# Products of zeros on TensorE at the head of nine norms, in a two-block transformer kernel

## The chip, the cores and the metric

The kernel runs on one core of one Trainium2 chip. The metric is device microseconds of one execution of the whole program, and a version is judged by the median of several runs. The kernel before stands at 3431.86 us. Engines are named as in the profile: PE (TensorE, the matrix engine; PEld is its weight load), DVE (VectorE), ACT (ScalarE), POOL (GpSimd), SP (SyncE, which issues the transfers).

## The reference, cut to what matters

The input is 256 rows of 1024 numbers. Two blocks follow each other. The first has two layers, each of them half a feed-forward part, a mixer, and another half feed-forward part, with an RMS norm ahead of each of the six parts. The second has two layers with a layer norm ahead of the first mixer and after each mixer and feed-forward part; the last feed-forward part is a mixture of experts.

```python
def rmsnorm(x, g):
    y = xf * lax.rsqrt(jnp.mean(xf * xf, axis=-1, keepdims=True) + RMS_EPS)
    return (y * g).astype(x.dtype)

def layer_norm(x, g, b):
    mu = jnp.mean(xf, -1, keepdims=True)
    var = jnp.mean(jnp.square(xf - mu), -1, keepdims=True)
    return ((xf - mu) * lax.rsqrt(var + LN_EPS) * g + b).astype(x.dtype)

x = x + 0.5 * swiglu(rmsnorm(x, norm_w[l, 0]), w_gate, w_up, w_down)   # six rmsnorms in all
h = layer_norm(ALPHA * h + mix, ln_mix_g, ln_mix_b)                    # second block
```

The products of zeros in the change compute nothing of this.

## The kernel before, in words

The program is a row of stages, one after the other. Each stage is one block in which every engine has its own instruction list; at the end of a stage all engines meet at a barrier, and then the next stage's lists begin. Inside a stage the engines wait for each other by semaphores alone.

Nine stages begin with one of two norm classes: `Rms` six times (the four feed-forward stages of the first block, the even mixer and the odd mixer) and `LayerNorm` three times (two mixer stages and the dense feed-forward stage of the second block). I call these nine places heads and number them in order of time. In the profile their first transposes start at 22.20 (head 1), 230.77, 399.90, 598.20, 803.78 and 938.36 (head 6) for `Rms`, and at 1146.42, 1651.31 and 1864.39 (heads 7 to 9) for `LayerNorm`. Another norm, `norm_stage` ahead of the experts, has code of its own and is not touched.

A head goes like this. The rows x lie in two tiles of 128 rows (t = 0, 1) by 1024. In `Rms`, DVE and ACT each square and sum one tile (L348, L363), ACT takes the root (L366), DVE inverts it and scales both tiles (L353), counting `normed` up after each. In `LayerNorm` DVE does the statistics of both tiles (L418 to L420) and scales them (L425). PE has nothing to do until `normed` rises: its list in the stage begins with `norm.tensor`, which waits and then, in `norm_turn` (L494 to L500), transposes 8 pieces of 128 by 128 of tile 0 and 8 of tile 1 by products with the identity, all recorded at L498. They go to banks 4 to 7 of PSUM, two pieces of 256 columns in each. As soon as both halves of a piece have arrived (`packed`), ACT scales the piece into `act_high` (Rms L375; in LayerNorm into `cat`, L453, from which DVE makes `act_high`, L430), and DVE makes the rest `act_low` (L357 or L434). In `LayerNorm`, POOL waits for the last transposes and then scales and shifts the rows themselves with four operations of 128 by 1024 (L462, L465).

Then PE multiplies by the weights. Every product is done as three passes, high by high, high by low and low by high (`three_passes`, L824 to L832, all recorded at L830). The first unit of weights is taken up piece by piece: in the feed-forward stages PE waits before each of the eight pieces until its `act_low` is there (L765), makes three passes of 256 columns, and does the second half of the unit without further waits. Weights come by DMA into rings; ACT and DVE split each unit into a high and a low part (L639 and L686 in the feed-forward stages, other lines in the mixers).

`c.zeros` is a tile of 32 partitions by 512 zeros in bf16, set once at the start. Each feed-forward stage already multiplies it by itself four times (`clear`, L748) to clear four banks. Bank 3 of PSUM, `c.ps[:, 3, :]`, is not in use while a norm runs.

Of the kernel before, what the change touches and what calls it, by code (L numbers as in the profile page):

```python
# [20 lines left out]
P = 128  # L21
# [35 lines left out]
class Signal:  # L57
# [5 lines left out]
    def advance(self, n):  # L63
        self.base += n
# [267 lines left out]
class Rms:  # L332
# [47 lines left out]

    def tensor(self, pe):
        c, nc = self.c, self.c.nc
        for t in range(TT):
            pe.wait_ge(self.normed.sem, self.normed.base + t + 1)
            norm_turn(c, self, t, c.work[:, D * t:D * t + D])
# [10 lines left out]
class LayerNorm:  # L396
# [73 lines left out]

    def tensor(self, pe):
        c = self.c
        for t in range(TT):
            pe.wait_ge(self.normed.sem, self.normed.base + t + 1)
            norm_turn(c, self, t, c.x[:, t, :])

    def advance(self):
        self.summed.advance(2)
        self.rooted.advance(2)
        self.normed.advance(2)  # L480
        self.packed.advance(4)
        self.made.advance(8)
        self.high.advance(8)
        self.low.advance(8)
        self.loaded.advance(32)
        self.scaled.advance(4)


def norm_bank(c, k):
# [4 lines left out]
def norm_turn(c, norm, t, rows):  # L494

    for b in range(4):
        for k in (b, b + 4):
            last = c.nc.tensor.transpose(norm_bank(c, k)[:, P * t:P * t + P], rows[:, P * k:P * k + P], c.ident)  # L498
        if t == TT - 1:
            last.then_inc(norm.packed.sem, 1)  # L500
# [2908 lines left out]
def enter_phase(c, phase):  # L3409


    c.phase.close()
    c.phases += 1
    tensor = lambda name, dtype, *shape: c.phase.enter_context(
        c.nc.sbuf_tensor("%s_%d" % (name, c.phases), [P, *shape], dtype))[...]
    F32R = mybir.dt.float32r
    if phase != "experts":
        c.seg = tensor("seg", F32, 32, T)
    if phase == "mixer":
        c.held_high, c.held_low = tensor("held_high", F32R, KD, T), tensor("held_low", F32R, KD, T)  # L3420
        c.weight_high_more = tensor("weight_high_more", F32R, KD * GW)
        c.gates = [tensor("gate%d" % n, F32, 2, T) for n in range(4)]
        return
    c.hT = tensor("hT", F32, KD, T)
    c.ring_more = tensor("ring_more", F32, 2, KD * GW)
    c.raw = [m[:, n, :] for m in (c.ring, c.ring_more) for n in range(2)]
    if phase == "dense":
        c.hidden_high, c.hidden_low = tensor("hidden_high", F32R, 4, T), tensor("hidden_low", F32R, 4, T)
        return
    c.x_parts = tensor("x_high", F32R, TT, D), tensor("x_low", F32R, TT, D)  # L3430
    c.picks, c.given = tensor("picks", F32R, TT, EXPERTS, SLOTS), tensor("given", F32R, 2, T)
    c.slot_high, c.slot_low = tensor("slot_high", F32R, 4, SLOTS), tensor("slot_low", F32R, 4, SLOTS)
    c.y_high, c.y_low = tensor("y_high", F32R, D), tensor("y_low", F32R, D)
# [227 lines left out]
```

## Time and profile before

| | |
|---|---|
| median of 3 runs | 3431.86 us (3428.11 to 3433.73) |
| the profiled execution | 3431.72 us |
| its span, first to last instruction | 3429.9 us |
| PE busy | 3151.0 us, 92% of the span |
| PEld, DVE, ACT, POOL busy | 83%, 67%, 53%, 6% |
| mean granted clock of PE | 0.958 of full speed |

Times in the rows are microseconds from the start of the span. Busy time of PE is modelled: products are pipelined, so the time from start to start says more than the duration of one. The granted clock has two levels here, 1.00 (2.4 GHz) and 0.50 (1.2 GHz); a number between them is a mean over a stretch. The 1.8 us between the span and the execution's own time lie outside the first and last instruction.

### The profile page before, as it was taken

What the parts mean: (1) busy time and instruction counts of PE and PEld (TensorE: products, weight loads), DVE (VectorE), ACT (ScalarE), POOL (GpSimd) and SP (SyncE); (2) the same over time, 40 slices, a digit from 0 to 9 for tenths busy, and PEclk for the clock granted to TensorE, in tenths of its full rate; (3) what the DMA queues carried; (4) which work ended last, traced back from release to release, by engine and by line L of the source; (5) the groups of instructions that cost most, each with busy time, mean ns of one, the idle gap of its engine ahead of it and who ended that gap; (6) DMA issues with size and microseconds to landing.
All of it is one profiled execution on the core that took longest, in us unless ns stands there. A gap on an engine that the chain in (4) does not pass through costs nothing. (4 is left out here: it accounts for less than half of the span.)

```text
span 3429.9 us, 49788 instructions
## 1 busy us (share of the span) xinstructions
PE 3151.0 (92%) x20302; PEld 2832.8 (83%) x20302; DVE 2283.2 (67%) x2468; ACT 1823.3 (53%) x2145; POOL 206.2 (6%) x113
## 2 busy tenths in 40 slices
PE   6998799998899799889898998997999999999996
PEld 6987698987699799879797988887888888888885
DVE  3455445788744566565546466545799899899997
ACT  3444444432334355464343455652777777777775
POOL 0000000002300111010101011100000000000000
PEclk9998899999999899999899999997999999999998
DMA  4542255443245443334454433334899999999995
GB/s 156 188 185 102 74 184 200 173 176 113 77 171 189 150 140 131 124 112 159 148 184 143 151 136 123 125 134 162 304 356 358 352 351 359 355 353 354 356 355 202
DMA packets 97378, 700.17 MB, mean 204 GB/s; under 512 B 10928, under 2 KB 11440, under 8 KB 13488
## 3 DMA queue, kind: packets, MB, share of 16 engines
q1 hardware_dynamic: 97200, 697.68, 55.6%
q8 instruction: 125, 2.05, 0.2%
q14 instruction: 53, 0.43, 0.0%
HBM read 696.07 MB, written 1.05 MB: 203 GB/s over the span
## 5 line engine op out<-in xcount | busy, mean ns | idle before, releaser
L830 PE MATMUL ps<-act_high,weight_low 128*128 128x256 f32 x3104 | 887.6, 286 | 0.0
L830 PE MATMUL ps<-act_high,weight_high 128*128 128x256 f32 x2720 | 788.0, 290 | 43.3 <-DVE act_low L434 22.5
L830 PE MATMUL ps<-act_low,weight_high 128*128 128x256 f32 x2720 | 779.0, 286 | 0.0
L830 PEld LDWEIGHTS ps<-act_high,weight_low 128*128 128x128 f32 x3104 | 605.7, 195 | 0.0
L830 PEld LDWEIGHTS ps<-act_high,weight_high 128*128 128x128 f32 x2720 | 532.0, 196 | 55.2 <-issue 20.3
L830 PEld LDWEIGHTS ps<-act_low,weight_high 128*128 128x128 f32 x2720 | 532.4, 196 | 2.3 <-issue 0.2
L830 PE MATMUL ps<-weight_low,act_high 128*128 128x512 f32 (+2 forms) x1456 | 515.1, 354 | 0.0
L830 PE MATMUL ps<-weight_high,act_high 128*128 128x512 f32 (+2 forms) x1296 | 478.6, 369 | 9.8 <-DVE weight_low L2902 3.3
L830 PE MATMUL ps<-weight_high,act_low 128*128 128x512 f32 (+2 forms) x1296 | 470.2, 363 | 0.0
L686 DVE TENSOR_TENSOR weight_low<-ring,weight_high 128x2048 fp32r<-128x2048 f32 x108 | 247.4, 2291 | 250.0 <-ACT weight_high L639 249.9
L639 ACT ACTIVATE weight_high<-ring 128x2048 fp32r<-128x2048 f32 x108 | 206.6, 1914 | 351.4 <-PE ps L830 351.3
L2483 DVE TENSOR_TENSOR weight_low<-ring,weight_high 128x2048 fp32r<-128x2048 f32 x82 | 189.8, 2314 | 231.7 <-PE ps L830 149.5
L830 PEld LDWEIGHTS ps<-weight_low,act_high 128*128 128x128 f32 x1456 | 278.6, 191 | 36.0 <-issue 1.0
L830 PEld LDWEIGHTS ps<-weight_high,act_high 128*128 128x128 f32 x1296 | 248.1, 191 | 51.2 <-issue 10.6
L2902 DVE TENSOR_TENSOR weight_low<-ring,weight_high 128x1024 fp32r<-128x1024 f32 x224 | 271.9, 1224 | 23.1 <-ACT weight_high L2894 9.1
L2902 DVE TENSOR_TENSOR weight_low<-ring_more,weight_high 128x1024 fp32r<-128x1024 f32 x224 | 269.0, 1222 | 24.3 <-ACT weight_high L2894 20.7
L830 PEld LDWEIGHTS ps<-weight_high,act_low 128*128 128x128 f32 x1296 | 247.5, 191 | 38.3
L2894 ACT ACTIVATE weight_high<-ring_more 128x1024 fp32r<-128x1024 f32 x224 | 237.3, 1060 | 65.6 <-PE ps L830 65.5
L2894 ACT ACTIVATE weight_high<-ring 128x1024 fp32r<-128x1024 f32 x224 | 236.2, 1062 | 63.9 <-PE ps L830 57.5
L639 ACT ACTIVATE weight_high<-ring_more 128x2048 fp32r<-128x2048 f32 x53 | 101.5, 1916 | 155.5 <-PE ps L830 155.5
L830 PE MATMUL ps<-weight_high,hidden_high 128*128 128x512 f32 x456 | 178.3, 391 | 5.7 <-DVE weight_low L686 4.1
L830 PE MATMUL ps<-weight_high,slot_high 128*128 128x512 f32 x448 | 178.1, 398 | 3.0 <-DVE weight_low L2902 3.0
(448 smaller groups left out, 5787.1 us busy)
## 6 DMA issues: line engine op xcount, KB each, us to landing
ring<-in_l_moe_up SPq DMA_DIRECT2D x110, 1024.0 KB, 5.3
ring_more<-in_l_moe_down SPq DMA_DIRECT2D x110, 1024.0 KB, 5.1
ring<-in_l_w_in SPq DMA_DIRECT2D x90, 1024.0 KB, 4.8
vtm<-in_l_moe_gate SPq DMA_DIRECT2D x55, 1024.0 KB, 5.8
merged<-in_l_moe_gate SPq DMA_DIRECT2D x55, 1024.0 KB, 5.5
ring<-in_l_ffn_down SPq DMA_DIRECT2D x52, 1024.0 KB, 4.9
ring<-in_l_ffn_up SPq DMA_DIRECT2D x35, 1024.0 KB, 4.8
ring_more<-in_l_ffn_gate SPq DMA_DIRECT2D x32, 1024.0 KB, 4.8
```

The source lines that it names most:

```text
L639: nc.scalar.activation(highs[slot], raws[raw], ACT.Copy).then_inc(high.sem, 1)
L686: nc.vector.tensor_tensor(lows[slot], raws[raw], highs[slot].bitcast(F32), ALU.subtract).then_inc(low.sem, 1)
L830: ins = nc.tensor.matmul(out, still[a], moving[b], start=first and n == 0, stop=last and n == 2, skip_group_check=True)
L2483: nc.vector.tensor_tensor(weight_low[u % 2], raws[u % 2], weight_high[u % 3].bitcast(F32), ALU.subtract).then_inc(low.sem, 1)
L2894: self.c.nc.scalar.activation(self.half(u, h)[0], raw[:, HALF * h:HALF * h + HALF], ACT.Copy)\
L2902: self.c.nc.vector.tensor_tensor(low, raw[:, HALF * h:HALF * h + HALF], high.bitcast(F32), ALU.subtract)\
```

## The change

A new function `keep_running` issues n products of the tile of zeros with itself (32 by 128 held, 32 by 512 streamed) into bank 3. `Rms.tensor` calls it with 11, `LayerNorm.tensor` with 17, ahead of the first wait for `normed`. The products wait for nothing and signal nothing. Everything else is as before.

```diff
     def tensor(self, pe):
         c, nc = self.c, self.c.nc
+        keep_running(c, 11)
         for t in range(TT):
             pe.wait_ge(self.normed.sem, self.normed.base + t + 1)
             norm_turn(c, self, t, c.work[:, D * t:D * t + D])
@@ LayerNorm
     def tensor(self, pe):
         c = self.c
+        keep_running(c, 17)
         for t in range(TT):
             pe.wait_ge(self.normed.sem, self.normed.base + t + 1)
             norm_turn(c, self, t, c.x[:, t, :])
+def keep_running(c, n):
+    for _ in range(n):
+        c.nc.tensor.matmul(c.ps[:, 3, :], c.zeros[:, 0:P], c.zeros, start=True, stop=True)
```

## Rows read from the trace of the kernel before

**Rows 1.** The page's first part: busy time, share of the span, instructions.
```profile
PE 3151.0 (92%) x20302; PEld 2832.8 (83%) x20302; DVE 2283.2 (67%) x2468; ACT 1823.3 (53%) x2145; POOL 206.2 (6%) x113
```

**Rows 2.** Waits of PE: us in total, times, longest.
```profile
PE ps L498 <- DVE work L353: 44.2, 6, 22.2
PE ps L498 <- DVE x L425: 26.4, 3, 13.0
```

**Rows 3.** Windows from stage start to first transpose: length, busy times, PEclk, DMA.
```profile
19.49:22.20 2.71, 0.00 (x0) 0.00 (x1) 2.21 (x5) 1.45 (x3) 0.00 (x0) 1.00 1.00 423
397.20:399.90 2.70, 0.00 (x0) 0.00 (x1) 2.20 (x5) 2.48 (x4) 0.00 (x0) 1.00 0.43 115
1141.80:1146.42 4.62, 0.00 (x1) 0.00 (x1) 4.35 (x11) 1.15 (x3) 0.00 (x0) 0.50 0.79 227
1859.80:1864.39 4.59, 0.00 (x0) 0.00 (x0) 4.34 (x11) 1.14 (x3) 0.00 (x0) 0.62 0.74 220
```

**Rows 4.** Timeline of head 3, DVE, PE and ACT: start, length, instruction.
```profile
399.09 1.42 DVE L353 TENSOR_SCALAR work<-x,small 128x1024 f32<-128x1024 f32 x2
...
399.90 3.61 PE L498 MATMUL ps<-ident,work 128*128 128x128 f32 x16 [3.90 <-DVE work L353]
...
402.27 3.21 ACT L375 ACTIVATE act_high<-ps,gains_fm 128x256 fp32r<-128x256 f32 x8 [1.61 <-PE ps L498]
...
402.78 3.33 DVE L357 SCALAR_TENSOR_TENSOR act_low<-ps,gains_fm,act_high 128x256 fp32r<-128x256 f32 x8 [2.27 <-ACT act_high L375]
```

**Rows 5.** Windows of PE's transposes alone (L498), heads 2 and 6.
```profile
230.77:234.45 3.68, 3.68 (x16) 0.50 0.68 285
938.36:939.29 0.93, 0.93 (x8) 1.00 1.00 423
```

**Rows 6.** Timeline of head 6, ACT.
```profile
939.92 3.21 ACT L375 ACTIVATE act_high<-ps,gains_fm 128x256 fp32r<-128x256 f32 x8 [0.80 <-PE ps L498]
```

**Rows 7.** Windows, passes (L830) while DVE makes `act_low`: heads 2, 3, 5, 6.
```profile
234.34:237.04 2.70, 2.70 (x16) 0.66 0.00 0
403.41:406.12 2.71, 2.71 (x20) 1.00 0.27 112
807.35:810.05 2.70, 2.70 (x14) 0.58 0.05 21
941.06:943.76 2.70, 2.70 (x16) 0.69 0.58 246
```

**Rows 8.** Timeline, PE, the four products of zeros of head 3's stage.
```profile
415.36 1.03 PE L748 MATMUL ps<-zeros 32*128 32x512 bf16 x4
```

**Rows 9.** Timeline, PE, two passes in a row in heads 2 and 5.
```profile
237.14 0.28 PE L830 MATMUL ps<-act_low,weight_high 128*128 128x256 f32 x1
237.26 0.28 PE L830 MATMUL ps<-act_high,weight_low 128*128 128x256 f32 x1
...
807.91 0.41 PE L830 MATMUL ps<-act_high,weight_low 128*128 128x256 f32 x1
808.13 0.41 PE L830 MATMUL ps<-act_high,weight_high 128*128 128x256 f32 x1
```

**Rows 10.** Windows of PE around head 4, and from head 1 to 2.
```profile
38.20:229.35 191.15, 184.77 (x1297) 1.00 0.50 183
...
597.99:601.40 3.41, 3.20 (x15) 0.50 1.00 418
601.40:604.80 3.40, 3.33 (x26) 1.00 0.31 128
```

**Rows 11.** Timeline of head 1, PE.
```profile
32.02 0.58 PE L830 MATMUL ps<-act_high,weight_high 128*128 128x256 f32 x1 [6.15 <-DVE weight_low L686]
```

**Rows 12.** Timeline of head 9, POOL and DVE.
```profile
1868.06 4.86 POOL L462 TENSOR_TENSOR x<-x,rowbuf 128x1024 f32<-128x1024 f32 x2 [203.24 <-PE ps L498]
1872.86 4.90 POOL L465 TENSOR_TENSOR x<-x,rowbuf 128x1024 f32<-128x1024 f32 x2
...
1868.09 2.59 DVE L434 TENSOR_TENSOR act_low<-cat,act_high 128x256 fp32r<-128x256 f32 x1
...
1878.37 0.41 DVE L434 TENSOR_TENSOR act_low<-cat,act_high 128x256 fp32r<-128x256 f32 x1
```

## The prediction

> **What bounds the kernel now.** The first part of the page comes first: PE is busy for 3151 of 3430 us [rows 1], so a stage is as long as its products plus the places where PE has none. Then the waits of PE by whom it waited for: the longest is the wait of the first transposes for the scaled rows, 44.2 us in the six `Rms` heads (22.2 of it the start of the program) and 26.4 us in the three `LayerNorm` heads [rows 2]. DVE and ACT work through these waits [rows 3], and the change takes nothing from that work. So the waits themselves cannot shrink; what can is what comes behind them, by the clock. The windows of the transposes show it: 16 take 3.68 us at 0.50, the 1.2 GHz level, in head 2, while the first eight of head 6, at 1.00, take 0.93 [rows 5]. PE had been idle before each of them, 3.90 us in head 3 [rows 4], and came back to half clock.
>
> **What is added.** 11 products six times and 17 three times, each of 512 columns, with its weight load. The kernel's own four products of zeros take 1.03 us [rows 8]. A pass lasts 0.28 us but the next starts 0.12 later [rows 9], so 0.16 of the 1.03 is tail, and one product costs 0.22 at full clock: 2.4 us for 11, 3.7 for 17. At half clock none stands in the trace. Below it cannot be under 0.22; above, a pass of 256 columns starts every 0.22 us at half [rows 9], twice that is 0.43 for 512. I take 0.43, since passes and transposes both slow by nearly two: 4.7 us for 11, 7.3 for 17.
>
> From the start of a stage to its first transpose there are 2.7 us in an `Rms` head and 4.6 in a `LayerNorm` head [rows 3]. At full clock the products therefore end before the rows are there and cost nothing; at half they end 2.0 and 2.7 us late. Nothing else is queued behind them but the transposes, and no other engine reads bank 3. The products bring no DMA and move no step on another queue.
>
> **What the clock gives back, heads 2 to 6.** With PE idle only the 1.2 us between the last product and the stage's start (3.90 less 2.70 in head 3 [rows 3, 4]; 1.7 in heads 2 and 4) and otherwise busy, I take the clock to stay at full. First gain: ACT's first evacuation starts 2.37 us after the first transpose in head 3 [rows 4], 1.56 in head 6, where only the later transposes were at half [rows 5, 6]. ACT needs ten transposes; at 0.93 for eight they take 1.16, and 0.2 for latency makes 1.36. That is 1.0 us earlier in each of heads 2 to 5 and 0.2 in head 6: 4.2 us. DVE's eight operations of 3.33 us follow 0.5 behind ACT [rows 4] and set PE's pace whatever its clock, so no more is to be had in heads 3 and 4. Second gain: in heads 2, 5 and 6 PE was still at half while DVE made `act_low`, and had 16, 14 and 16 passes in that time against 20 in head 3 [rows 7]. At 0.12 a pass the lag is 0.5, 0.7 and 0.5 us: 1.7 us, which a full clock saves. Both gains reach the end, because PE then runs its units without a break (head 1 to 2: 184.8 busy of 191.2 us [rows 10]) and ACT and DVE are shifted with it. Together 5.9 us. Off this I take 0.5, an estimate, for a fall that comes in spite of the products in heads 2 and 4, whose gap is half a microsecond longer.
>
> That transposes hold the clock as products do is read from head 4: 15 of them and nothing else, 3.20 us busy of 3.41 at half, and the next stretch is at full [rows 10]. The Trainium skill says otherwise, on the page "TensorE: Matmul & The Clock Gate", Part 4: PE-mode transpose: "HAM K=8/8 doesn't engage" for transposes, that is, they do not count as work for the clock. The trace disagrees in the head just named; what the rule would make of the time is rival D.
>
> **Head 1** starts cold: PE has done nothing yet, and the clock's record begins only with the full stretch from 38.20 [rows 10]; the 1.00 that the window of head 1 prints is no record. I take half. The 11 products would end at 4.7 us plus a start of 0.1, against 2.71 [rows 3]: up to 2.1 us late. If the clock rises under them, they end earlier and the transposes run at full, down to no loss. Everything behind waits: ACT's evacuation, then its splitting of the first weights, then `weight_low`, for which PE stood 6.15 us [rows 11]. Nothing covers the delay. I take 0.9, in the middle.
>
> **Heads 7 to 9.** Head 7 begins at half and head 9 falls during the wait (0.50 and 0.62 over it [rows 3]), because PE idles several us before the stage starts. There 17 products that begin or soon go on at half and speed up under way end about 1.2 us late; the transposes at full then give back 1.0. Bounds: 1.0 won, 2.7 lost each. Head 8 has a short gap before it and should win 1.0 at the first evacuation. But behind these heads stands another wait: POOL starts its four row operations, 9.8 us, when the transposes end, and while they run DVE's pieces take 2.59 us instead of 0.41 [rows 12]. Earlier transposes also start POOL earlier, with fewer pieces made before it; PE waits for those pieces, and its clock falls again there. So little of the 1.0 gets through, 0.3 in head 8. Heads 7 and 9 I put at 0.2 lost and 0.1 lost: 0.0 for the three.
>
> **Sum.** 5.9 − 0.5 − 0.9 + 0.0 = 4.5 us off the profiled execution's own 3431.7 (span 3429.9 and 1.8 around it), which is the median of the runs within 0.2: 3427.2, 0.13% faster. A measurement of this kernel can tell about 0.2%, 6.9 us, from no change, so the likeliest verdict is no difference.
>
> **Rivals.**
> A, slower: products of 32 rows of zeros do not hold the clock. PE falls as before, and the products themselves run at half on the way of the transposes. For: no stretch of the trace has such products alone. Against: four of them stand in the full-clock stretch after head 1 [rows 8, 10] with no fall. In an `Rms` head that falls f us after the stage's start the products end at 4.8 − f, so it decides where f is under 2.1. Price: head 1 2.1, heads 7 and 9 2.7 each, head 8 0.6, and 0.3 in the mean for heads 2 to 6, 1.5: 9.6 us, 3441.
>
> B, faster than I say: no loss in head 1 (0), no fall in heads 2 and 4, and each `LayerNorm` head brings its whole 1.0. 5.9 + 3.0 = 8.9 us, 3422.8. For: in heads 7 to 9 DVE's last piece is tied to POOL's end, and that comes 1.8 us earlier with fast transposes. Against: the cold start of heads 1 and 7.
>
> C, the gain is hidden: heads 2 to 6 end where they did, because a later wait of the stage (for weights, or the mixers' DVE chains) takes up the microsecond. For: PE still waits for others inside the mixers. Against: those waits follow from PE's own products. Only the loss of head 1 is left: 3432.6.
>
> D, the page's rule: transposes uncounted, the clock falls under them and the first passes run at half. The 1.7 us are not regained and heads 3 and 4 lose 0.7 each as head 5 did: 4.5 − 3.1 = 1.4 us, 3430.3. Against it stands head 4 [rows 10].
>
> **How the numbers follow.** Forecast (gain between 2 and 7.5 us) 0.53, A 0.12, B 0.20, C 0.12, D 0.03. Faster by over 0.2% needs under 3425.0: B and 0.06 of the forecast's upper end, 0.26. Slower, over 3438.7: A and 0.01, 0.13. The rest, 0.61, is no difference. The range reaches to B with head 8's POOL gain on top, 3421.5, and past C to half the price of head 1 and heads 7 and 9 going wrong, 3434; it leaves out A and a little beyond B, under 0.2.
>
> **What would show it.** Right: in heads 2 to 6 the clock stands at 1.00 from the stage's start to the first passes, 16 transposes take about 1.9 us, ACT's first evacuation comes 1.4 us after the first transpose, and 20 passes fit beside `act_low`; the first transposes of heads 1, 7 and 9 come one to two us later after the stage's start than before. Wrong: products of zeros 0.43 apart in heads 2 to 6 and transposes behind schedule (A); heads shorter, but the next waits longer by as much (C); half clock at the first passes after fast transposes (D).

## The result

The change made the kernel slower: 3440.72 us in the median of nine runs (3436.06 to 3442.03) against 3431.86 before, ratio 1.0024 with a 95% interval of 1.0014 to 1.0034, some 8 us. The prediction said 3427.2. Rival A, to which I gave 0.12, said 3441.

The profiled execution is the fastest of the nine: 3436.06 us, span 3434.3. Its page first (busy time, share of the span, instructions), beside [rows 1]:

```profile
PE 3184.6 (93%) x20419; PEld 2842.6 (83%) x20419; DVE 2283.4 (66%) x2468; ACT 1822.6 (53%) x2145; POOL 206.2 (6%) x113
```

PE is busy for 33.6 us more and its weight loads (PEld) for 9.8, and 117 products more are there; DVE, ACT and POOL hardly moved. Then windows of PE in the changed kernel (length, busy and count, granted clock, DMA): head 3's products and what follows them, head 6's transposes, and the products of heads 7 and 9. They answer to [rows 3, 5].

```profile
398.42:400.95 2.53, 2.53 (x11) 1.00 0.44 87
400.95:404.36 3.41, 3.29 (x17) 0.50 1.00 423
938.74:940.70 1.96, 1.96 (x16) 1.00 0.97 410
1141.46:1148.80 7.34, 7.34 (x18) 0.50 0.69 285
1861.24:1868.01 6.77, 6.77 (x18) 0.55 0.79 283
```

In head 3 PE multiplied zeros without a break for 2.53 us at full clock, and at the end of it the clock fell to half all the same: before, with PE idle, it fell 2.8 us after the stage's start, now 2.6. In head 7 PE was busy for 7.34 us at half and the clock did not rise. The timeline of heads 3 and 7 shows what that costs (start, length, instruction, idle before):

```profile
398.42 2.53 PE L495 MATMUL ps<-zeros 32*128 32x512 bf16 x11 [1.25 <-PEq L904]
401.07 3.55 PE L507 MATMUL ps<-ident,work 128*128 128x128 f32 x16
```

```profile
1141.46 7.41 PE L495 MATMUL ps<-zeros 32*128 32x512 bf16 x17 [8.47 <-PEq L3231]
1148.80 3.45 PE L507 MATMUL ps<-ident,x 128*128 128x128 f32 x16
```

Head 3's transposes start on time and take as long as in [rows 4] (3.55 against 3.61). Head 7's start 7.4 us after the stage's start, against 4.6 [rows 3]: the rows were there, and PE was still busy with zeros at 0.43 us each.

To follow the time through the stages I cut every trace at two places of each head: where PE is released from the barrier at the stage's start, and where the first unit's 48 passes end. "Head" is the stretch between the two, "rest" the one up to the next head. Every number is worked out from the times of these instructions.

| us | before | the change | difference |
|---|---|---|---|
| head 1 | 21.26 | 22.95 | +1.69 |
| heads 2, 3, 4, 5, 6 | 14.54, 12.47, 12.48, 13.26, 12.14 | 14.28, 12.50, 12.50, 12.16, 11.34 | −0.26, +0.03, +0.02, −1.10, −0.80 |
| heads 7, 8, 9 | 24.99, 25.80, 24.48 | 27.11, 25.99, 26.96 | +2.12, +0.19, +2.48 |
| everything else, in sum | 3268.5 | 3268.5 | 0.0 |

Heads 1, 7 and 9 lose 6.3 us, head 8 0.2, and heads 2 to 6 win 2.1, nearly all of it in heads 5 and 6. Head 5 had 6.8 us of half clock before and 3.4 now, though 6.8 again in two of the three other traces with such products; in head 6 all 16 transposes came to stand in full clock, where before only the first eight did [rows 5]. The sum is 4.4, the distance of the two profiled executions.

The traces of the versions below bear out heads 1, 7 and 9. Head 1 takes 22.3 to 23.0 us in all four traces with products on 32 or 64 rows in it and 19.9 to 21.3 in the six without products there; head 7 takes 27.1 to 28.2 against 25.0 to 25.4, head 9 26.9 to 27.0 against 24.5 to 25.0, each in four traces with and four without (the two with POOL's edit, below, left aside). That is between 6 and 7 us of the 8. Heads 2 to 6 together go either way: 62.5 to 66.8 us with such products, 64.1 to 64.9 without.

The median run of the change is 4.7 us further off than the profiled one, and there is no trace of it. In that, the parts outside the heads count too: in the traces of this study single stretches between two heads differ by steps of about 1.5 us, mostly with a fall of the clock in some later gap, in places that change from one execution to the next. Their sum is 2 to 14 us longer in every other trace than in the two of the table, in versions without any products too (6.5 us with POOL's edit alone, below). Single traces therefore tell about heads, and only ratios of many runs about the whole.

### The profile page after: what moved, and what is told of

It reads as the page before. It is cut to its first block and busy times, and to the rows that moved or that the text cites. A ratio compares the mean times of both kernels' runs of the same rounds, so it can differ in the third digit from the quotient of the medians.

```text
span 3434.3 us, 50022 instructions
## 1 busy us (share of the span) xinstructions
PE 3184.6 (93%) x20419; PEld 2842.6 (83%) x20419; DVE 2283.4 (66%) x2468; ACT 1822.6 (53%) x2145; POOL 206.2 (6%) x113
## 5 line engine op out<-in xcount | busy, mean ns | idle before, releaser
L839 PEld LDWEIGHTS ps<-weight_high,act_high 128*128 128x128 f32 x1296 | 248.8, 192 | 50.9 <-issue 10.2
```

The costliest lines, as they stand in the source:

```text
L839: ins = nc.tensor.matmul(out, still[a], moving[b], start=first and n == 0, stop=last and n == 2, skip_group_check=True)
```

## The experiments

The first four ask why the products did not hold the clock, and where the cost lies. The theories: the 32 rows (R), the zeros (D), both, or neither.

**128 rows of zeros.** A tile of its own is set once at the start.

```diff
+    c.warm = c.stack.enter_context(nc.sbuf_tensor("warm", [P, 512], mybir.dt.bfloat16))[...]
+            nc.vector.memset(c.warm, 0.0)
-        c.nc.tensor.matmul(c.ps[:, 3, :], c.zeros[:, 0:P], c.zeros, start=True, stop=True)
+        c.nc.tensor.matmul(c.ps[:, 3, :], c.warm[0:128, 0:P], c.warm[0:128, :], start=True, stop=True)
```

> The change as it is, with the products' tile of zeros 128 partitions high in place of 32 (a tile of its own, set once at the start). Theory R (rows: products that hold only 32 of the array's 128 rows count too little for the clock): the clock stays at 1.00 through the products in heads 3 to 6, rises under them in head 7 before the first transpose, and the time falls to what was predicted for products that hold the clock, about 4.5 us under the kernel before (ratio 0.9987). Theory D (data: products of zeros do not count, however many rows): as the change: the clock falls during or right after the products in at least three of heads 2 to 6, head 7's 17 products stay 0.43 us apart, and the time is 5 to 11 us over the kernel before (1.0024).

Measured: 0.9992 (0.9982 to 1.0001), median 3428.69. Its windows of heads 3 and 7, products and what follows:

```profile
395.66:398.31 2.65, 2.54 (x12) 1.00 0.41 105
398.31:401.72 3.41, 2.89 (x24) 1.00 1.01 425
1135.52:1138.62 3.10, 3.10 (x8) 0.50 0.68 176
1138.62:1140.70 2.08, 2.08 (x12) 1.00 1.07 404
```

The clock stands at 1.00 through head 3, and rises under head 7's products. Same zeros, same columns, same count: theory R holds and theory D falls. The transposes and ACT's evacuations of head 3 (timeline):

```profile
398.31 1.97 PE L507 MATMUL ps<-ident,work 128*128 128x128 f32 x16
...
399.66 3.03 ACT L375 ACTIVATE act_high<-ps,gains_fm 128x256 fp32r<-128x256 f32 x8 [0.59 <-PE ps L507]
```

16 transposes take 1.97 us and ACT begins 1.35 after the first, where it was 2.37 [rows 4].

**32 rows of values.** The tile is filled with the input's first 512 columns, and 32 of its partitions are used.

```diff
+            dve.wait_ge(loaded.sem, loaded.base + 16 * len(loads))
+            c.vchain(dve, nc.vector.tensor_copy(c.warm, c.x[:, 0, 0:512]))
+        c.nc.tensor.matmul(c.ps[:, 3, :], c.warm[0:32, 0:P], c.warm[0:32, :], start=True, stop=True)
```

> The change as it is, 32 partitions as now, but the products run on values (the first 512 columns of the input's rows, cast to bf16 once at the start, which costs some 0.5 us there) in place of zeros. Theory D (data): the clock stays at 1.00 in heads 3 to 6 and rises under head 7's products: about 4 us under the kernel before (0.9988). Theory R (rows): as the change, 1.0024, with the clock falling in heads 2 to 5 and head 7's products 0.43 us apart.

Measured: 1.0028 (1.0018 to 1.0037). The windows of head 3, products and after, and of head 7's products:

```profile
401.56:404.21 2.65, 2.53 (x12) 1.00 0.41 117
404.34:407.75 3.41, 3.41 (x17) 0.50 0.99 416
1148.46:1155.80 7.34, 7.34 (x18) 0.50 0.72 284
```

As in the change, the clock falls in heads 2 to 5: values do not help, theory D falls from this side too.

**128 rows of values.** Both edits together.

> 128 partitions and values (as above) together. Theories R and D, and the theory that it takes both: the clock is held in heads 2 to 6 (1.00 from the stage's start to the first passes; 16 transposes in about 1.9 us), head 7's products speed up under way, and the time is about 4 us under the kernel before (0.9988, between 0.998 and 1.000). If the clock falls all the same, neither rows nor data is the reason, but what such a chain of independent products is to the clock, and the time stays at 1.002.

Measured: 0.9998 (0.9989 to 1.0008), with the clock held in heads 2 to 6 as with zeros; head 3's stretch after the products:

```profile
398.53:401.17 2.64, 2.53 (x11) 1.00 0.39 99
401.17:404.50 3.33, 2.81 (x23) 1.00 1.02 433
```

That is within the expected range of 0.998 to 1.000; the expected 0.9988 itself lies just outside the interval. The copy sets the first stage back by 0.6 us (PE released at 19.97, with zeros 19.37); the rest of the difference to the run with zeros is within the two intervals.

**Products in the Rms heads alone.** `keep_running(c, 17)` is taken out; 32 rows of zeros, as in the change.

> The change with its 11 products in the six Rms heads alone; the three LayerNorm heads are as before. Theory A of the prediction (products run at half clock in the way of the transposes): of the 8.3 us that the change costs in the mean, heads 7 to 9 hold some 6, so this is 2 to 4 us over the kernel before (1.0005 to 1.0012). Rival: the cost is spread by PE's longer code or by a wait elsewhere, then it goes with the number of products (66 of 117): about 4.7 us over (1.0014).

Measured: 1.0003 (0.9994 to 1.0013), 1.0 us, less than either theory's number, but its interval holds the first. Its trace, which is of the slowest of its ten runs, shows in head 3 how A works in an `Rms` head when the clock falls early, here 1.3 us after the stage's start: the last products run at half and the first transpose comes 3.7 us after the start, where it was 2.7. In heads 4 and 5 the fall comes after 2.0 us and the transpose after 3.0.

```profile
401.70:402.99 1.29, 1.24 (x6) 1.00 0.03 6
402.99:405.37 2.38, 2.38 (x7) 0.50 0.87 293
```

In head 6 of the same trace the clock does not fall: the window below, from the stage's start to the end of the first unit, is of this run. The three windows after it are of the kernel before, from the start of head 6 to past the fall.

```profile
945.46:956.80 11.34, 10.65 (x77) 1.00 0.53 192
...
935.66:938.36 2.70, 0.00 (x0) 1.00 0.42 109
938.36:939.32 0.96, 0.96 (x9) 1.00 0.97 410
939.32:942.74 3.42, 3.42 (x18) 0.50 0.98 412
```

So it is in all four traces with 11 products on 32 or 64 rows in head 6, while in all three without products there the clock falls 3.6 to 4.0 us after the start. Such products are therefore not nothing to the clock; they are too little in heads 2 to 5.

**Products in the LayerNorm heads alone.** `keep_running(c, 11)` is taken out.

> The change with its 17 products in the three LayerNorm heads alone, the six Rms heads as before. Theory A (products that do not hold the clock lie at half clock in the way of the transposes): by the trace of the change heads 7 to 9 start their transposes 2.8, 0.6 and 2.2 us later after the stage's start than before, and the version without them stands at 1.0003, so this one is 5 to 7 us over the kernel before (1.0015 to 1.0021). Rival (cost by number of products): 51 of 117 products, 3.6 us (1.0010).

Measured: 1.0013 (1.0003 to 1.0022), 4.5 us, between the two theories. Its trace has heads 7, 8 and 9 at 28.17, 25.94 and 26.92 us, 5.8 over before in sum, with transposes 7.39, 4.75 and 6.33 us after the stage's start. Alone and together the two halves cost 5.5 and 8 us; the intervals are too wide to say whether they add. By the sizes, most of the cost is in the three LayerNorm heads, though the intervals of the two halves overlap.

**64 rows.** The same as the run with 128 rows of zeros, with `c.warm[0:64, ...]`.

> The change with products of zeros that hold 64 of the array's rows (32 in the change, 128 in the run that held the clock). If the clock's upkeep goes with the rows in proportion: 64 rows are on the edge, the clock falls in some of heads 2 to 6 and head 7's products stay at half for their whole length: 0 to 5 us over the kernel before (1.000 to 1.0015). If it takes only more than 32 rows: as with 128 rows, 0.999 to 1.000, head 7's products speed up. If it takes all 128: as the change, 1.0024.

Measured: 1.0017 (1.0007 to 1.0027). Windows of head 4, around the end of the products, and of head 7's products:

```profile
599.02:601.66 2.64, 2.53 (x11) 0.99 0.45 115
601.62:605.03 3.41, 3.37 (x16) 0.50 1.02 430
1145.61:1152.95 7.34, 7.34 (x17) 0.50 0.81 286
```

The clock falls in heads 2 to 5 and does not rise in head 7. 64 rows behave as 32 here. The first and the third of the expectations are not told apart: both have the clock fall, and the interval holds times of both.

**128 rows by 32 columns.** A quarter of the array again, turned the other way.

```diff
+        c.nc.tensor.matmul(c.ps[0:32, 3, :], c.warm[0:128, 0:32], c.warm[0:128, :], start=True, stop=True)
```

> The change's counts with products of zeros that hold 128 rows by 32 columns of the array, in place of 32 rows by 128 columns. If what counts for the clock is the rows that are streamed in, the clock is held as with 128 by 128: 1.00 through heads 3 to 6, head 7's products speed up, 0.999 to 1.000. If it is the part of the array in use, a quarter either way, it falls as in the change: 1.002, head 7's products 0.43 us apart throughout.

Measured: 0.9995 (0.9985 to 1.0005). Heads 3 and 7, products and after:

```profile
397.48:400.13 2.65, 2.54 (x12) 1.00 0.46 133
400.13:403.50 3.37, 2.85 (x23) 1.00 1.01 423
1141.41:1144.33 2.92, 2.92 (x7) 0.50 0.59 166
1144.33:1146.60 2.27, 2.27 (x12) 1.00 1.05 433
```

Held, as with 128 columns. What counts is the rows that are streamed in, not the part of the array in use: 128 by 32 is a quarter of it and held the clock, 64 by 128 is half of it and did not.

**128 rows, in heads 2 to 6 and 8 alone.** `keep_running` returns in heads 1, 7 and 9.

> Products of zeros on 128 rows in heads 2 to 6 and 8 alone; none in heads 1, 7 and 9, where PE is at half or comes there before the stage starts. Theory: the stages 2 to 6 end their first unit 7.0 us sooner in sum (by the trace of the 128-row run), head 8 0.9; of this some 2.5 us are given back where the clock now falls in the gap after the four clearing products of 32 rows that it survived before; heads 1, 7 and 9 cost nothing. So 5 us under the kernel before: 0.9984, between 0.9975 and 0.9992. Rival (heads 1, 7 and 9 cost nothing with 128 rows already, since the transposes win back the delay): as the 128-row run, 0.9992.

Measured: 1.0001 (0.9991 to 1.0010); a miss. The heads won what they should (heads 2 to 6 7.1 us, head 8 0.8), and the profiled execution, the slowest of its ten, gave back more than that: its stretches after heads 1, 3, 4, 5, 8 and 9 are 1.5, 2.7, 1.5, 2.8, 2.7 and 2.5 us longer than before. Its ten runs lie between 3427.7 and 3437.9. Leaving products out of heads 1, 7 and 9 brought nothing over the run with 128 rows everywhere, which is what the rival said; the two intervals overlap.

**The four clearing products on 128 rows too.**

```diff
-                        nc.tensor.matmul(ps[:, 4 + 2 * t + n, :], c.zeros[:, 0:P], c.zeros, start=True, stop=False,
+                        nc.tensor.matmul(ps[:, 4 + 2 * t + n, :], c.warm[:, 0:P], c.warm, start=True, stop=False,
```

> Products of zeros on 128 rows in heads 2 to 6 and 8, none in heads 1, 7 and 9, and the four clearing products of each feed-forward stage on 128 rows too. Theory (the time that the held heads win is given back where the clock falls in the 1.9 us gap after the clearing products of 32 rows, which count too little like those of the change): no fall there any more, so the parts after heads 1, 3, 4 and 8 are at their shorter values (185.9, 185.8, 193.1 and 187.3 us) and the time is 5 to 8 us under the kernel before (0.9977 to 0.9986). Rival (the fall there goes by the gap alone): as without it, 0.999 to 1.0005, the longer values (187.3, 187.1 to 188.6, 194.6, 190.0) in at least two of the four.

Measured: 0.9992 (0.9982 to 1.0001). In all five places of the version without it the clock fell within some 4 us of the clearing products; here in three. Two places of this one, each with the window of the products and the gap, and the one after:

```profile
411.50:414.50 3.00, 1.02 (x6) 1.00 0.00 0
414.50:418.00 3.50, 3.48 (x29) 1.00 0.65 250
608.60:611.80 3.20, 1.20 (x7) 1.00 0.01 3
611.80:615.20 3.40, 3.40 (x17) 0.50 0.67 226
```

The first held, the second fell, with the same products before them. The kernel before had one such fall in five with 32 rows, and POOL's edit alone, below, three. So this run does not settle what the clearing products do; the theory's "no fall there any more" is wrong.

**POOL's row operations later, in the kernel before.** The prediction had put little on heads 7 to 9 because POOL holds up DVE there. One line tests it by itself.

```diff
-        pool.wait_ge(self.packed.sem, self.packed.base + 4)
+        pool.wait_ge(self.low.sem, self.low.base + KD)
```

> The kernel before, without products; one edit: in LayerNorm POOL waits for the last act_low piece in place of the last transposes, so that its four row operations start some 8 us later. Theory P (POOL's row operations, 9.8 us, hold up DVE's pieces, and so PE, in heads 7 to 9): DVE's eight pieces take some 5 us in place of 12.6, PE's two waits of 3 to 4 us go, and 6 to 7 us are saved in each of the three heads: 18 to 21 us, 0.994. Rival: POOL then holds DVE's next work, the splitting of the weights, and PE waits there instead: 0.998 to 1.000.

Measured: 0.9926 (0.9909 to 0.9942), 25 us (20 to 31), more than the 18 to 21 expected, though the interval reaches into them. Head 9's DVE and POOL in this version, beside [rows 12]:

```profile
1854.89 0.42 DVE L434 TENSOR_TENSOR act_low<-cat,act_high 128x256 fp32r<-128x256 f32 x1
1855.43 0.42 DVE L434 TENSOR_TENSOR act_low<-cat,act_high 128x256 fp32r<-128x256 f32 x1
...
1858.79 2.29 DVE L2483 TENSOR_TENSOR weight_low<-ring,weight_high 128x2048 fp32r<-128x2048 f32 x1
```

```profile
1858.95 8.81 POOL L462 TENSOR_TENSOR x<-x,rowbuf 128x1024 f32<-128x1024 f32 x2 [194.84 <-DVE act_low L434]
1867.71 6.81 POOL L465 TENSOR_TENSOR x<-x,rowbuf 128x1024 f32<-128x1024 f32 x2
```

Every piece takes 0.42 us, none 2.59, and the heads end after 16.53, 16.88 and 14.89 us: 8.5, 8.9 and 9.6 less than before. The clock has a part in that: PE stands at half for 12.6, 10.2 and 6.8 us of these heads, where it was 22.8, 20.5 and 17.1. POOL and DVE still hold each other up later (POOL's operations take 15.6 us where they took 9.8), but there PE has work. The Trainium skill names a reason on the page "SBUF — State Buffer", section "Who interferes with whom": a DVE instruction with two inputs in SBUF contends with a POOL instruction that reads SBUF. The trace agrees, with 0.42 against 2.59 us. In the kernel before the casts between the pieces, which have one input, are stretched as well; head 9 there:

```profile
1867.88 0.29 DVE L430 CAST act_high<-cat 128x256 fp32r<-128x256 f32 x1 [0.16 <-ACT cat L453]
...
1870.60 2.46 DVE L430 CAST act_high<-cat 128x256 fp32r<-128x256 f32 x1
```

**Both together.** The version with 128 rows in heads 2 to 6, 8 and the clearing products, and POOL's later start.

> The version with 128 rows in heads 2 to 6 and 8 and in the clearing products, and POOL's row operations waiting for the last act_low piece. If the two gains add, 24.9 us for POOL and 5 to 8 us for the clock: 30 to 33 us under the kernel before, 0.9904 to 0.9912. Rival (with POOL out of the way nothing is left for the clock in head 8, and heads 2 to 6 give back as before): 24 to 27 us, 0.992 to 0.993.

Measured: 0.9913 (0.9900 to 0.9927), 3402.35 us, the best of the study, 29.5 us under the kernel before. With POOL out of the way, head 8 takes 14.86 us against 16.88 without products: the 2.0 us that the clock is worth there come through. Its window from the first transpose to the end of the first unit has no fall:

```profile
1636.98:1647.19 10.21, 9.00 (x66) 1.00 0.58 221
```

The gain over POOL's edit alone is 4 to 5 us, just under what the two gains would add up to and over what the rival said. Its interval overlaps that of POOL's edit, so only the heads show it surely: heads 2 to 6 and 8 are 8.3 us shorter than with POOL's edit alone.

## Why the prediction was wrong

**The step that failed** is "With PE idle only the 1.2 us [...] and otherwise busy, I take the clock to stay at full." PE was busy, and the clock fell, because the products stream 32 rows. The run with 128 rows and nothing else changed holds the clock in all of heads 2 to 6; 32 rows of values and 64 rows of zeros do not. I had named it as rival A and argued against it with four clearing products inside a full-clock stretch. That was weak: they stand among hundreds of passes on 128 rows, and four products of 0.22 us say nothing of eleven with nothing else around them. Such products were not nothing, as head 6 shows, where the clock held over them, but in heads 2 to 5 they were too little.

**The prices were right, and A's sum in part by luck.** 0.22 us for a product at full and 0.43 at half are what the trace has (2.53 us for 11 with the tail, 7.41 for 17). Rival A's terms came out so: head 1's transposes 2.1 us later (4.83 after the stage's start; 2.1 said), head 7's 2.75 and head 9's 2.2 (2.7 each), head 8's 0.6 (0.6). As lengths of these four heads that is 6.5 us, where A had 8.1. For heads 2 to 6 it said 1.5 lost; the profiled execution won 2.1 there, and the other three traces with products on 32 or 64 rows in these heads lie between 2.4 won and 1.9 lost. These two terms make up the distance between A's 3441 and this one execution. The median is where A put it, but part of it must lie outside the heads, where A had put nothing and no trace of a median run shows it: A's mechanism is shown, its sum came out partly by luck.

**The gain, where the clock is held,** was undersized: heads 2 to 6 win 1.90, 1.13, 1.14, 2.08 and 0.80 us with 128 rows, 7.1 in sum, against 5.9. Its two parts are as described, ACT's first evacuation at 1.35 us after the first transpose (1.36 said) and no lag of the passes. That PE came back to half clock after each of these waits was read rightly for heads 2, 4 and 5 alone: in heads 3 and 6 of the kernel before the clock fell 0.1 and 1.0 us after the first transpose. That the gain reaches the end whole was too simple. With 128 rows the whole kernel is 2.7 us faster by the ratio (0.9992), with an interval from a loss of 0.3 to a gain of 6. In the profiled execution the stretches after heads 1, 3, 8 and 9 were 1.5, 1.2, 2.7 and 1.6 us longer. My 4.5 us lies in that interval, and so does no gain at all; the interval of the run with values (0.9989 to 1.0008) leaves 4.5 us out. So "Both gains reach the end" is not shown even where the clock is held: the heads end 7.1 us earlier, and in the whole 0 to 3 us of it were measured.

**Heads 7 to 9.** The POOL mechanism is as told. In head 8 with 128 rows POOL starts right after the faster transposes and takes DVE from its second cast on; PE's first pass comes 7.3 us after the first transpose, where it was 4.3 before. Still 0.9 of the 1.0 us got through, not 0.3, because DVE's last piece also comes earlier with POOL's end (1.3 and 1.8 us), as rival B had it. Heads 7 and 9, which I had put near zero, won 1.2 and lost 1.1 with 128 rows. And I had read POOL's hold as a reason why the change would win little, not as the 25 us that it was.

**Rivals C and D.** C (heads 2 to 6 end where they did) falls as it stands: with 128 rows they end 7.1 us earlier. What is lost again lies outside the heads, but that the gain brings it about is not shown: outside the heads the clock falls 24 times in the trace of the kernel before and 26 to 32 times in all the others, of which POOL's edit alone, without any products, has 27. D (transposes do not count for the clock) falls: with 128 rows head 3 stays at 1.00 through 16 transposes and into the first passes. This goes against the Trainium skill's sentence that the prediction quotes from "TensorE: Matmul & The Clock Gate", Part 4, as head 4 did before [rows 10].

**Open.** How many rows over 64 it takes was not tried, nor whether it goes in proportion or by a step. Why an execution falls in one later gap and not in the next; the runs show it as scatter of 1.5 us steps and the study did not pin it. Whether the clearing products on 128 rows help is unclear as well.

## What to carry to other kernels

Work that is to keep PE's clock up should be shaped like the work it stands in for: in these runs products on 128 rows held it, whatever the values and even with 32 columns, and products on 32 or 64 rows did not in four of five heads, though PE was busy without a break. Size such filler for half clock, not for full, wherever PE may already be cold, since there it stands in the way of what it was to speed up (2.1 to 2.8 us in heads 1, 7 and 9; filler of that smaller size was not tried). And look at the waits behind the place that is being sped up: the hold of POOL on DVE right after these transposes was worth 25 us, the clock in heads 2 to 6 seven in the heads and 0 to 3 in the whole.

## What the runs showed of the hardware that I had not expected

- The clock's upkeep followed the rows of a product, not its time on PE: 11 products on 32 or 64 rows, 2.53 us without a gap, did not keep it at 2.4 GHz in heads 2 to 5, and 17 on 32 or 64 rows, 7.4 us, did not bring it there in head 7. On 128 rows 11 kept it up in heads 2 to 6, and in head 7 it rose after 3.1 us of them (2.9 with 32 columns).
- Products on 32 or 64 rows still do something: in head 6 the clock held over them in four traces of four, and fell in three of three without products.
- Zeros count as much as values, and 128 rows by 32 columns as much as 128 by 128.
- The rows make no difference to the price: 11 products took 2.53 us on 32 rows, 2.54 on 128.
- One POOL operation of 128 by 1024 with two inputs stretches a DVE operation from 0.28 or 0.42 us to about 2.5, as long as itself.
